# A hybrid attention and mLSTM layer on eight cores: projections that follow the modulation chunk by chunk, moved statistics, a reordered head of the scans and a reordered last head pair

## The chip, the cores and the metric

The kernel runs on the 8 cores of one Trainium2 chip, one sample of the batch on each; the cores exchange nothing. The metric is the device time of one execution in microseconds (us), which is that of the slowest core. Before the change its median over three runs is 630.89 us (630.86 to 631.74).

## What is computed

Each sample has 2048 latent tokens and 256 context tokens of width 1024. One layer is applied:

```
h  = layer_norm(x) * g + b;   hc = layer_norm(ctx) * g + b
u  = h * (1 + scale) + shift           # from silu(c) @ w_ada; context tokens use c_ctx
q_a, kv_a, k_r, z_a, x_m, o_m, z_m = split(u @ w_in)
q, k, v = low-rank projections of rms_norm(q_a), rms_norm(kv_a); rotary part on q and k_r
att = softmax(q k^T / sqrt(96)) v      # 8 heads, 2048 queries, 2304 keys
xc  = silu(conv3(x_m));  mLSTM over xc, x_m in both directions, 4 heads, from the context's state
hb  = layer_norm(sigmoid(o_m) * (h_fwd + h_bwd)) * mh_g + skip * xc
y   = concat(att * silu(z_a), hb * silu(z_m)) @ w_out
out = layer_norm(ALPHA * h + gate * y) * ln_g + ln_b
```

## The kernel before

Every engine has its own program; they meet by semaphores and at two block barriers. So there are three stages.

**Front (L199 to L661).** The tokens are 18 tiles of 128 rows, loaded in order by SP into six buffers (`load`, L207); loads 6 and up wait for the second half of the weights wxm (L215) and then for the normalisation that frees their buffer. VectorE takes each tile's statistics (`statistics(i)`: tiles 2i and 2i+1, L523) and normalises tiles 0 to 9; GpSimd normalises tiles 10 to 17 (L263). TensorE transposes them (`transposes`, L317), ScalarE copies them into uT (`gather`, L458), and VectorE multiplies and adds the modulation in place, in blocks: block 0 is the 256 context tokens, blocks 1 to 4 have 512 tokens. `modulate(j)` (L541) is eight instructions, one for each 128 rows of the 1024 features (a chunk), and only the last of them raises v_uT. `project(j)` on TensorE (L330) waits for v_uT at j + 1, then computes four features f of eight matmuls, which run over the same chunks k. Each result is copied to xmT, f 0 and 2 by ScalarE, f 1 and 3 by VectorE (`x_feature`, L605); convolution (L353), silu (L499), values (L378), gates (L366) and keys (L381) follow. PSUM results go through a ring of four banks in the order of the list `groups` (L148). VectorE's order around block 1 is written out by hand (L631 to L643). GpSimd also prepares the residual of tiles 12, 13, 10 and 11 (FRONT_MADE, L296), waiting for the last modulation (v_uT at 5); SP writes them out (L228).

**Scans (L783 to L1195).** 36 chunks of 128 tokens, 18 backward and then 18 forward. The generator `plan()` interleaves "state", "qk" and "out" of the chunks with its 82 projections, spread by their costs, and every engine walks the same plan. Its beginning is: tables, projections 0 to 3 (kv and kr of block 0, its statistics, kv of block 1), state 0, qk 2, state 1, qk 3, projection 4 (kr of block 1), state 2, projection 5 (q of block 1), out 2. `weigh(n)` on GpSimd (L803) makes the weighted values of chunk n, which TensorE's state matmuls (L951) read; VectorE updates the state (L1141, L1144). A kr projection is multiplied on VectorE with the rotary tables `rope` (L1096), which SP loads at the start (L789). WBb, the 1 MB of weights for the projections za (from number 27 on), is GpSimd's first DMA (L801). SP also writes the gate vector out transposed, in 4-byte pieces (L790), and later loads `rope2` (L793).

**Attention (L1427 to the end).** 16 head pairs P (four pairs of heads, four blocks of queries) of 18 slots each; a slot is a score of two matmuls (L1653), one exponential of ScalarE (L1725) and a product (L1669). A planner (L1268 to L1387) puts all other work at times counted in slots: `put(table, at, step)`, one table for TensorE (pe), VectorE (ve) and GpSimd (po), each sorted by time. Among it are key projections of the pairs 1 to 3 (evacuated at L1764), spread into KA by SP (L1448 to L1463), and the output projection (op, L1677) with its LayerNorm on VectorE (oadd L1870, bn L1875, odev L1883, ofin L1890). Output tiles 0 to 11 go through the slots; the last four through `tail` matmuls and `last(lt)` (L1829) behind the last exponential. Pair 2's keys are copied to their second buffer in one transfer and then in part back to the first in another (L1460, L1463), and the scores of pair 2 wait for these in turn.

## Time and profile before

| | us |
|---|---|
| median of three runs | 630.89 |
| the profiled execution | 636.4 |
| its span, first to last instruction, slowest core (6) | 634.9 |
| spans of the other cores | 623.6 to 628.2 |
| TensorE, VectorE, ScalarE, GpSimd busy on core 6 | 537.6, 437.0, 441.1, 298.4 |
| first matmul of the scans, core 6 | 134.1 |
| first exponential of the attention, core 6 | 325.7 |

All rows below are of core 6 unless they name another. Times are counted from the first instruction of the core. In a timeline a row is one or more instructions of a line (x8 is eight of them): start, length, engine, line, operation, result and sources, and in square brackets how long the engine had been idle before it and what ended that. A name can be an older one of the same memory: `rope` also stands for wxm and raw, `extra` for the rotary tables, `ycatT` for w_ada, `wkv` for one of the buffers PT. Busy times of matmuls overlap.

### The profile page before, as it was taken

Reading aid. Unit: us, or ns where it says so; the run is one execution under the profiler, and the core shown is the slowest. Engines: PE = TensorE matmul, PEld = TensorE weight load, DVE = VectorE, ACT = ScalarE, POOL = GpSimd, SP = SyncE. Lnnn points to the kernel's source line nnn. Section 1 sums busy time; section 2 is a strip of 40 time slices with the busy share of each in tenths; the row PEclk is TensorE's granted clock in tenths of the full one; section 3 lists DMA queues with packets and bytes.
Section 4 is the critical chain, followed back from the end, with each engine's and each line's share of the span. In section 5 each row is a group of like instructions: output and inputs, shape, how many; then the busy total and the mean of one; then the engine's idle time right before and its main releaser. Section 6 shows DMA issues by size and latency. Waiting matters only on the chain. (4 is left out here: it accounts for less than half of the span.)

```text
span 634.9 us, 16358 instructions; the slowest of 8 cores (623.6 to 634.9 us)
## 1 busy us (share of the span) xinstructions
PE 537.6 (85%) x5503; PEld 317.5 (50%) x5503; DVE 437.0 (69%) x1165; ACT 441.1 (69%) x641; POOL 298.4 (47%) x317
## 2 busy tenths in 40 slices
PE   0249489984886999999999899999999999999893
PEld 0235345562443555555555565555555555555551
DVE  1745864233787664778777875577878877788677
ACT  2031555542565764566679999999999999999862
POOL 5000266943343653131102357866776666666524
PEclk9967799978999999999999999999999999999997
DMA  8996387259200854000037633202233212112014
GB/s 168 201 162 206 137 183 123 99 63 43 42 1 2 137 34 67 2 1 2 2 76 151 126 68 107 68 2 69 100 102 101 68 58 79 66 38 68 34 35 165
DMA packets 40592, 51.68 MB, mean 81 GB/s; under 512 B 9952, under 2 KB 31456, under 8 KB 40384
## 3 DMA queue, kind: packets, MB, share of 16 engines
q1 hardware_dynamic: 24640, 36.51, 20.2%
q0 software_dynamic: 15872, 14.14, 17.0%
q8 instruction: 46, 0.75, 0.5%
q14 instruction: 34, 0.28, 0.2%
HBM read 50.90 MB, written 10.49 MB: 97 GB/s over the span
## 5 line engine op out<-in xcount | busy, mean ns | idle before, releaser
L1725 ACT ACTIVATE PT<-pair 128x1024 bf16<-128x1024 f32 x245 | 237.0, 1037 | 7.2 <-PE pair L1653 5.6
L1653 PE MATMUL pair<-Qh,Kn 128*128 128x512 bf16 x432 | 128.3, 378 | 4.1 <-DMA Kn<-Kn 2.0
L1669 PEld LDWEIGHTS pair<-VA,PT 128*128 128x128 bf16 x1960 | 87.4, 97 | 45.0 <-issue 0.5
L1669 PE MATMUL pair<-VA,PT 128*128 128x65 bf16 x1960 | 95.5, 193 | 0.0
L1677 PE MATMUL pair<-wout,ycatT 128*128 128x512 bf16 x256 | 71.0, 379 | 0.7 <-DVE uT L1783 0.7
L809 POOL TENSOR_TENSOR Vw<-Vtm,wt 128x516 bf16<-128x516 bf16 x36 | 38.1, 1062 | 68.4 <-PE pair L961 63.9
L1039 ACT ACTIVATE Cs<-Cst,Et 128x129 bf16<-128x129 f32 x128 | 41.0, 396 | 14.8 <-DVE Cst L1144 14.8
L337 PE MATMUL pair<-uT,rope 128*128 128x512 bf16 (+1 forms) x160 | 37.3, 400 | 11.4 <-DVE uT L546 11.2
L1725 ACT ACTIVATE wkv<-pair 128x1024 bf16<-128x1024 f32 x43 | 44.8, 1042 | 1.0 <-PE pair L1653 0.8
L1653 PE MATMUL pair<-Qh,Kh 128*128 128x512 bf16 x144 | 42.7, 378 | 2.3 <-PEq L783 1.1
L1653 PEld LDWEIGHTS pair<-Qh,Kn 128*128 128x128 bf16 x432 | 32.5, 97 | 23.2 <-issue 7.1
L1144 DVE SCALAR_TENSOR_TENSOR Cst<-Cst,Et,pair 128x129 f32<-128x129 f32 x136 | 38.0, 342 | 7.2 <-PE pair L951 7.2
L926 PE MATMUL pair<-uT,WBa 128*128 128x512 bf16 (+1 forms) x144 | 36.1, 400 | 5.5 <-ACT rope L1006 4.2
L822 POOL TENSOR_TENSOR wq<-rope 128x512 bf16<-128x512 f32 (+1 forms) x13 | 13.3, 1021 | 43.0 <-ACT rope L1006 38.4
L1526 POOL TENSOR_TENSOR ycatT<-uT 128x512 bf16<-128x512 f32 x16 | 18.9, 1181 | 29.2 <-DVE uT L1783 29.2
L267 POOL TENSOR_SCALAR stats<-stats 128x2 f32<-128x2 f32 x4 | 0.8, 192 | 67.3 <-DVE stats L531 67.2
L1774 DVE TENSOR_TENSOR Qh<-pair,rope 128x512 bf16<-128x512 f32 x30 | 20.6, 687 | 16.6 <-PE pair L1630 16.6
L337 PEld LDWEIGHTS pair<-uT,rope 128*128 128x128 bf16 x160 | 17.2, 110 | 29.3 <-issue 15.1
L912 PE MATMUL pair<-WBa,uT 128*128 128x512 bf16 x128 | 30.2, 379 | 0.5 <-ACT uT L1018 0.5
L489 ACT ACTIVATE xmT<-pair 128x512 bf16<-128x512 f32 (+1 forms) x10 | 5.6, 559 | 36.0 <-PE pair L337 36.0
L1135 DVE TENSOR_TENSOR S0m<-pair,tri_b 128x512 bf16<-128x512 f32 x32 | 22.0, 689 | 12.1 <-PE pair L945 11.6
L926 PE MATMUL pair<-uT,WBb 128*128 128x512 bf16 x128 | 30.2, 379 | 0.1
(268 smaller groups left out, 1182.6 us busy)
## 6 DMA issues: line engine op xcount, KB each, us to landing
ycatT<-w_ada POOLq DMA_DIRECT2D x6, 1024.0 KB, 22.0
extra<-x SPq DMA_DIRECT2D x6, 512.0 KB, 10.2
Kh<-x SPq DMA_DIRECT2D x6, 512.0 KB, 11.0
out<-uT SPq DMA_DIRECT2D x12, 256.0 KB, 2.6
uT<-x SPq DMA_DIRECT2D x10, 256.0 KB, 3.1
out<-xcT SPq DMA_DIRECT2D x10, 256.0 KB, 2.5
qnT<-x SPq DMA_DIRECT2D x4, 512.0 KB, 5.2
WBb<-w_in POOLq DMA_DIRECT2D x2, 1024.0 KB, 19.9
```

The source lines that it names most:

```text
L337: m = eng.matmul(bk[:, 0:N], lhsT=wxm[:, k, f * 128:(f + 1) * 128], rhs=uT[:, k, t0:t0 + N], start=(k == 0), stop=(k == 7))
L809: eng.tensor_tensor(out=Vw[n % 2][:, :, 0:129], in0=Vtm[:, ti, :, 0:129], in1=wt[:, dd, ti, :].unsqueeze(2).to_broadcast([128, 4, 129]), o ...
L912: m = eng.matmul(bk[:], lhsT=uT[:, k, t0 + f * 128:t0 + f * 128 + 128], rhs=W[:, k, :], start=(k == 0), stop=(k == 7))
L926: m = eng.matmul(bk[:, 0:N], lhsT=W[:, k, :], rhs=uT[:, k, t0:t0 + N], start=(k == 0), stop=(k == 7))
L1039: m = eng.activation(out=Cs[(n + 1) % 2][:, h, 0:129], in_=Cst[:, h, 0:129], func=AF.Copy, scale=Et[:, dd, ti, h:h + 1])
L1135: eng.tensor_tensor(out=S0m[n % 2][:], in0=bX.rearrange("p (h t) -> p h t", t=128), in1=tri_b[:, dd, :].unsqueeze(1).to_broadcast([128, 4, ...
L1144: m = eng.scalar_tensor_tensor(out=Cst[:, h, 0:129], in0=Cst[:, h, 0:129], scalar=Et[:, dd, ti, h:h + 1], in1=pupd[:, h, 0:129], op0=ALU.m ...
L1653: m = eng.matmul(SC[pair_no(g)][:, 512 * k:512 * k + 512], lhsT=KA[hp][a][:, kt * 128:kt * 128 + 128], rhs=Qh[a][:], start=True, stop=True)
L1669: m = eng.matmul(ACC[:, t, 0:65], lhsT=PT[slot_no(g)][:, k, 128 * t:128 * t + 128], rhs=VA[:, kt, 2 * hp + a, 0:65], start=(kt == 0 and t ...
L1677: m = eng.matmul(bk, lhsT=ycatT[:, k, j * 128:j * 128 + 128], rhs=wout[:, k, 512 * hf:512 * hf + 512], start=(k == 4 and j < 12), stop=(k ...
L1725: eng.activation(out=PT[slot_no(g)].rearrange("p k t -> p (k t)"), in_=SC[pair_no(g)][:], func=AF.Exp, scale=ATT_SCALE).then_inc(a_exp, 1)
L1774: m = eng.tensor_tensor(out=Qh[a][:], in0=bk, in1=rope2[:, qs], op=ALU.mult)
```

## The change

In the front each of the eight instructions of a modulation raises v_uT, and in `project` the first feature waits ahead of each of its matmuls for its own chunk. `statistics(3)` (tiles 6, 7) is taken ahead of `x_feature(1, 1)` instead of behind it, `statistics(4)` (tiles 8, 9) stays between `x_feature(1, 1)` and `x_feature(1, 3)`. ScalarE ends the front with one Exp on a small tile.

In the scans WBb is issued by GpSimd behind projection 5 and behind the landing of the rotary tables; SP's gate write stands behind its wait for the last q normalisation; `weigh(1)` moves ahead of projection 3's squaring; VectorE normalises what is due ahead of state 0.

In the attention the keys of pair 2 are evacuated to pair 3's first buffer and sent from there to both of their own, with the rotary rows of the first buffer copied once pair 1's keys have left it. The last head pair and the tail are reordered: mix 15 leaves the slots 13 to 14 of the last pair for its end, the output steps of tile 11 come earlier, and its last additions come ahead of the four `last` steps.

```diff
@@ front
-                e.wait_ge(v_uT, 5)
+                e.wait_ge(v_uT, 40)
...
             def project(j):
                 t0, N, c0 = xcols(j)
-                e.wait_ge(v_uT, j + 1)
...
                     for k in range(8):
+                        if f == 0:
+                            e.wait_ge(v_uT, 8 * j + k + 1)
                         m = eng.matmul(bk[:, 0:N], lhsT=wxm[:, k, f * 128:(f + 1) * 128], rhs=uT[:, k, t0:t0 + N],
...
+            e.wait_ge(a_scc, 1)
+            eng.activation(out=cc[:], in_=cc[:], func=AF.Exp, scale=0.0).then_inc(a_scc, 1)
...
                 for c in range(8):
-                    m = eng.tensor_scalar(out=uT[:, c, t0:t0 + N], in0=uT[:, c, t0:t0 + N],
...
-                m.then_inc(v_uT, 1)
+                    eng.tensor_scalar(out=uT[:, c, t0:t0 + N], in0=uT[:, c, t0:t0 + N],
...
+                                      op0=ALU.mult, op1=ALU.add).then_inc(v_uT, 1)
...
             x_feature(0, 3)
+            statistics(3)
             x_feature(1, 1)
-            statistics(3)
             statistics(4)
             x_feature(1, 3)
@@ scans: SP, GpSimd, VectorE
+            e.wait_ge(v_nrm, n_q(4))
             eng.dma_start(out=gate_d.rearrange("(c p) -> p c", p=128), in_=ada[:, 16:24, 0], allow_slow_non_contiguous=True).then_inc(d_gsc, 16)
-            e.wait_ge(v_nrm, n_q(4))
...
-            eng.dma_start(out=WBb[:], in_=win_v[:, :, C_ZA:C_ZA + 512]).then_inc(d_watt, 16)
...
                 if what == "state":
-                    if n + 1 < NC:
+                    if 0 < n < NC - 1:
                         weigh(n + 1)
                 elif what == "proj":
                     if n == 3:
                         weigh(0)
+                        weigh(1)
                     project(n)
+                    if n == 5:
+                        for a in range(2):
+                            e.wait_ge(d_rope[a], 16)
+                        eng.dma_start(out=WBb[:], in_=win_v[:, :, C_ZA:C_ZA + 512]).then_inc(d_watt, 16)
...
                 elif what == "state":
+                    if n == 0:
+                        while normed <= 2:
+                            normalise(normed)
+                            normed += 1
                     state(n)
@@ attention: the planner, last head pair and tail (T = 290.2)
-            todo.append((13.2, 14.1, "mix", 15))
+            todo.append((18.2, 18.9, "mix", 15))
...
-            put(po, p0 + 14.5, "mix", 15)
+            put(po, p0 + 19.5, "mix", 15)
...
-                           ((9.3, (4, 5, 6)), (10.3, (7, 0)), (12.3, (1, 2, 3)))):
+                           ((10.3, (4, 5, 6)), (11.3, (7, 0)), (12.3, (1, 2, 3)))):
...
-            put(ve, p0 + (13.0 if last else 15.5), "oadd", j, 0)
+            put(ve, p0 + (12.65 if last else 15.5), "oadd", j, 0)
...
-                           ((15.3, (4, 5, 6)), (16.3, (7, 0)), (17.3, (1, 2, 3)))):
+                           ((14.3, (4, 5, 6)), (15.3, (7, 0)), (16.3, (1, 2, 3)))):
...
-    for at, *what in ((0.1, "oadd", 11, 1), (4.0, "bn", 11, 1), (5, "last", 0), (6, "odev", 11, 0), (7, "odev", 11, 1), (8, "last", 1),
-                      (9, "ofin", 11, 0), (10, "ofin", 11, 1), (11, "last", 2), (12, "last", 3)):
+    for at, *what in ((-2.9, "oadd", 11, 1), (-2.6, "bn", 11, 1), (-0.5, "odev", 11, 0), (-0.4, "odev", 11, 1), (1, "ofin", 11, 0),
+                      (3.1, "ofin", 11, 1), (5, "last", 0), (8, "last", 1), (11, "last", 2), (12, "last", 3)):
...
-    put(po, T + 6, "ors", 11)
+    put(po, T - 1.2, "ors", 11)
@@ attention: SP, TensorE's score, VectorE's evacuation of keys
+            e.wait_ge(d_ka[0], 32)
+            for lo in (64, 96):
+                eng.dma_start(out=KA[2][0][lo:lo + 32, :], in_=Kh[0][64:96, :]).then_inc(d_kn[1], 16)
             e.wait_ge(d_gsc, 16)
...
-            for i in range(1, 3):
+            e.wait_ge(v_aux, ano["k", 2, 4] + 1)
+            for a in range(2):
+                eng.dma_start(out=KA[2][a][0:64, :], in_=KA[3][0][64 * a:64 * a + 64, :]).then_inc(d_ka[1], 16)
+            for i in range(2, 3):
...
-                    if P == 1:
-                        e.wait_ge(d_ka[0], 32)
-                        e.wait_ge(d_kn[0], 64)
+                    if P < 3:
+                        e.wait_ge(d_ka[P - 1], 32)
+                        e.wait_ge(d_kn[P - 1], 64)
...
-                    if hp == 2:
-                        e.wait_ge(d_ka[0], 32)
-                    m = eng.tensor_copy(out=KA[2 if hp == 1 else hp][0][:, t0:t0 + N], in_=bk[:, 0:N])
+                    if hp > 1:
+                        e.wait_ge(d_ka[hp - 2], 32)
+                    m = eng.tensor_copy(out=KA[min(hp + 1, 3)][0][:, t0:t0 + N], in_=bk[:, 0:N])
```

## Rows read from the trace of the kernel before

**Rows 1.** Spans and mean granted clock of the cores

```profile
core 1: 628.2 us, clock 0.974
...
core 6: 634.9 us, clock 0.963
```

**Rows 2.** Timeline, front, blocks 0 and 1 (start us, us, engine line operation)

```profile
46.60 4.72 DVE L546 TENSOR_SCALAR uT<-uT,AB 128x256 bf16<-128x256 bf16 x16 [0.25 <-DVE AB L599]
...
49.00 13.40 PE L337 MATMUL pair<-uT,rope 128*128 128x256 bf16 x64 [4.75 <-DVE uT L546]
...
65.03 0.67 DVE L608 CAST xmT<-pair 128x512 bf16<-128x512 f32 x1
...
65.84 0.49 PE L353 MATMUL pair<-xmT,dcw 128*128 128x256 bf16 x3 [2.46 <-DVE xmT L608]
```

**Rows 3.** DMA issues in 50.5:52.0 (tile 9) and 79.1:81.2 (tile 17), us to landing

```profile
extra<-x SPq DMA_DIRECT2D x1, 512.0 KB, 10.6
...
Kh<-x SPq DMA_DIRECT2D x1, 512.0 KB, 10.9
```

**Rows 4.** Timeline, front, blocks 2 and 3

```profile
74.32 2.65 DVE L546 TENSOR_SCALAR uT<-uT,AB 128x512 bf16<-128x512 bf16 x8
...
77.23 6.03 PE L337 MATMUL pair<-uT,rope 128*128 128x512 bf16 x16 [4.74 <-DVE uT L546]
...
91.71 2.65 DVE L546 TENSOR_SCALAR uT<-uT,AB 128x512 bf16<-128x512 bf16 x8
...
94.62 3.61 PE L337 MATMUL pair<-uT,rope 128*128 128x512 bf16 x16 [1.69 <-DVE uT L546]
```

**Rows 5.** Stretches of the front: busy PE, PEld, DVE, ACT, POOL, clock, DMA, GB/s

```profile
53.00:54.00 1.00, 1.00 (x6) 0.73 (x5) 0.10 (x1) 0.00 (x0) 0.00 (x0) 0.50 1.09 213
...
55.00:56.00 1.00, 1.00 (x9) 0.61 (x7) 0.40 (x1) 0.00 (x0) 0.00 (x0) 1.00 1.00 307
```

**Rows 6.** Timeline, head of the scans

```profile
133.91 1.28 ACT L981 ACT_TABLE_LOAD   x1 [2.18 <-PEq L199]
...
147.05 0.59 PE L951 MATMUL pair<-Vw,Ktm 128*128 128x129 bf16 x4 [4.22 <-POOL Vw L809]
...
147.86 3.16 PE L926 MATMUL pair<-uT,WBa 128*128 128x512 bf16 x8
...
151.32 1.89 PE L926 MATMUL pair<-uT,WBa 128*128 128x512 bf16 x8
...
154.88 0.69 DVE L1096 TENSOR_TENSOR Kh<-pair,extra 32x512 f32<-32x512 f32 x1 [5.94 <-DMA extra<-rope]
```

**Rows 7.** Core 7: first rotary product (L1096), landing of its tables; core 6: landing of WBb

```profile
146.81 0.69 DVE L1096 TENSOR_TENSOR Kh<-pair,extra 32x512 f32<-32x512 f32 x1 [2.37 <-PE pair L926]
...
DMA to landing us min/median/max: 3.3/5.1/7.0
...
DMA to landing us min/median/max: 31.0/31.0/31.0
```

**Rows 8.** Stretches of the scans, columns as in rows 5

```profile
170.00:190.00 20.00, 15.33 (x122) 8.61 (x122) 18.02 (x44) 12.23 (x29) 8.41 (x8) 1.00 0.00 1
...
230.00:250.00 20.00, 20.00 (x144) 11.21 (x143) 9.44 (x30) 10.60 (x25) 7.94 (x8) 1.00 0.50 52
```

**Rows 9.** Timeline of ScalarE, attention, start of the third head pair

```profile
362.09 3.85 ACT L1725 ACTIVATE PT<-pair 128x1024 bf16<-128x1024 f32 x4 [1.38 <-PE pair L1653]
```

**Rows 10.** Timeline, the last slots and the tail

```profile
603.16 1.94 ACT L1725 ACTIVATE PT<-pair 128x1024 bf16<-128x1024 f32 x2 [1.43 <-PE pair L1653]
...
613.08 10.74 PE L1677 MATMUL pair<-wout,ycatT 128*128 128x512 bf16 x49
...
616.28 2.42 DVE L1883 SCALAR_TENSOR_TENSOR uT<-uT,mvo,extra 128x512 f32<-128x512 f32 x2
...
627.15 1.29 DVE L1835 BATCH_NORM_STATS2 st6o<-pair 128x6 f32<-128x512 f32 x2
```

**Rows 11.** Groups of TensorE in 44:134: busy us, mean ns, idle before

```profile
L337 PE MATMUL pair<-uT,rope 128*128 128x512 bf16 x128 | 31.0, 401 | 6.6 <-DVE uT L546 6.4 <-ACT Ktm L477 0.2
```

More of the change, by code:

```diff
@@ L545, in modulate @@
                 for c in range(8):
-                    m = eng.tensor_scalar(out=uT[:, c, t0:t0 + N], in0=uT[:, c, t0:t0 + N],
-                                          scalar1=AB[:, jj, 0, c:c + 1], scalar2=AB[:, jj, 1, c:c + 1],
-                                          op0=ALU.mult, op1=ALU.add)
-                m.then_inc(v_uT, 1)
+                    eng.tensor_scalar(out=uT[:, c, t0:t0 + N], in0=uT[:, c, t0:t0 + N],
+                                      scalar1=AB[:, jj, 0, c:c + 1], scalar2=AB[:, jj, 1, c:c + 1],
+                                      op0=ALU.mult, op1=ALU.add).then_inc(v_uT, 1)
             def done(kind, j, f):
```

## The prediction

> **What bounds the kernel now.** The spans of the cores come first: the slowest, core 6, takes 634.9 us, the next 628.2 [rows 1]; the profiled execution took 636.4, 1.5 more than its span, and 5.5 more than the median of 630.89. What core 6 has to itself should therefore not be promised to the median. The timeline cut at the block barriers gives three stages: front to 133.6, scans to 324.3, attention to the end.
>
> Front: TensorE waits for VectorE whenever a block begins. Block 0's projection starts at 49.00 after 4.75 us of waiting, though its modulation began at 46.60 [rows 2]; block 2's starts 2.9 us after its modulation began, block 3's likewise [rows 4]. The fourth feature of block 0's convolution waits 2.46 us for a copy at 65.03 that stands behind both statistics [rows 2].
>
> Scans: TensorE waits 4.22 us for GpSimd's weighted values, then VectorE stands 5.94 us before the first rotary product until its tables land [rows 6]. After that nothing outside the core's engines enters: VectorE is busy 18.02 of 20 us in 170 to 190, TensorE 20.00 of 20 in 230 to 250 [rows 8]. The orders are fixed, so what the head saves should reach the end of the stage.
>
> Attention: ScalarE's exponentials run almost without a gap; 1.38 us are lost at the third head pair [rows 9], in the last slots 1.43 in one piece [rows 10] and some 1.2 beside it. The tail is VectorE's: its last statistics start at 627.15, though TensorE's last matmuls end at 623.8 (613.08 and 10.74) [rows 10].
>
> **Front, the sum.** Waiting per block of modulation lets block 0's first feature run beside the modulation. Its eight matmuls of 256 columns take 1.7 us at the lower level; the last chunk comes as before, so the feature ends 1.5 us earlier. The copy that held the convolution moves less than one might think: behind x_feature(0,3) come the statistics of tiles 6 and 7, then x_feature(1,1), then tiles 8 and 9. Tile 9's transfer, issued at 50.5, lands 10.6 us later, at 61.1 [rows 3], and its issue hangs on a weight load that the change leaves alone. One tile's statistics and the aggregation follow (1.6 us in all by the same instructions), so the copy starts at 62.7 instead of 65.03: 2.3 us. This is the clamp; without it the copy would go 4 us earlier. Block 2's modulation then starts at 72.0, its projection one instruction later (2.65 / 8 = 0.33): 72.4 against 77.23, 4.8 us [rows 4]. Part of that is lost again: tile 17, whose issue follows GpSimd's normalisation, took 10.9 us to land [rows 3], and block 3's modulation waits for its statistics in program order. It moves by the 2.3 us alone, to 89.4. Its first feature now ends with the last chunk, at 89.4 + 2.65 + 0.25 = 92.3, where it ended at 94.62 + 1.8 = 96.4 [rows 4]. Behind it TensorE sets the pace, so the front gives **4.1 us**. Ends: 1.5 (only the first feature) and 7 (both clamps open). The wait of GpSimd for 40 is the old wait for 5 in new units and costs nothing: it is met by the same eighth instruction of block 4.
>
> ScalarE's added Exp stands behind its last token copy, while the gate's 64 matmuls and VectorE's addition still run; they cover its load of 1.28 us [rows 6]. If that cover went, it would cost no more than it saves. Ahead of the scans it saves between 0 and 1.28; TensorE has a projection to run meanwhile, so I take 0.5 and count it in the next sum. By the Trainium skill ("ScalarE: Activation LUTs", What ACT_TABLE_LOAD costs) a switch of tables costs about 2.66 us, a drain of 1.38 included; the trace's row has the load's 1.28, and the sum by the page would be at most 1.4 us better.
>
> **Head of the scans, the sum.** GpSimd now weighs chunks 0 and 1 together ahead of a squaring that waited for ScalarE, and VectorE normalises before its first state. The state matmuls of chunk 1 go from 147.05 to 143.05: 4.0 of the 4.22, since they still need state 0's copy. The eight matmuls after them took 3.16 us at half rate behind that wait, 1.89 where there was none [rows 6]; without the gap I take 1.9, ending at 145.8. The rotary tables no longer share the queues with WBb (1 MB) and the gate's scatter, both issued later. Where they already had room they landed within 7.0 us, and VectorE waited for TensorE instead [rows 7]; so here by 141 to 144, no longer last. VectorE begins at 146.0 instead of 154.88: **8.9 us** on core 6. On a core like 7 the wait was 2.37 for TensorE and not 5.94 for a transfer [rows 6, 7]; there the head gives 3.6 less, 5.3. GpSimd's 1 us of issuing WBb and its wait for the tables come after project 5, when the tables have landed; behind them stand only weighings that wait for TensorE anyway. WBb took 31.0 us to land [rows 7]; from 150 this makes 181, and its first use stands 22 projections behind the issue, past the stretch to 190 [rows 8]. SP's scatter goes past rope2's loads only by half a microsecond of issue, with the next user of either over 70 us off. Ends of the head: 4.0 (the weighing alone) and 11 (more stretches back at full rate).
>
> **Attention, the sum.** The third pair's keys reach both buffers by two transfers at once, where one buffer took two in a row. That saves the 1.38 us [rows 9] less some crowding, as four rows more wait on one semaphore: **1.2**. SP now waits for d_ka[0] ahead of the gate row and gA; the scaling that needs them is over 10 us away and waits for wout anyway. Ends: 0 and 2.
>
> In the last slots the transposes of mix 15 leave the shared bank, which VectorE's residual held while TensorE stood: about 2 us of stall go. In the tail, odev, ofin and bn of tile 11 leave the stretch between the four last steps: 2.42 for the two odev [rows 10], as much for the two ofin of the same form, and 1.1. That is more than can be cashed, as TensorE's 49 matmuls then bound: the last statistics' second half would start at 623.85 instead of 627.8, 4.0 us. Two odev now stand ahead of the last end and may delay it by 0.6. Sum 2.0 + 4.0 - 0.6 = **5.4**; ends 2 and 7.
>
> **Total.** 4.1 + 8.9 + 1.2 + 5.4 = 19.6 us against this execution: 636.4 to 616.8. For the median I take the head at 5.3 in place of 8.9, as the lateness of the tables there is this core's: 16.0, so 614.9, rounded to 615.0.
>
> **Rivals.** *More full-rate time.* The granted clock was 0.50 at 53 us and 1.00 at 55 [rows 5]; block 2's 16 matmuls took 6.03 us, block 3's 3.61 [rows 4]. If shorter gaps keep the upper level, 2.4 us come back at block 2 and as much in the head: 610 to 612. For it: gaps halve. Against: tile landings swallow part.
>
> *The front is clamped.* The tile landings come later as loads shift, or the statistics in front of x_feature(1,1) hold that copy: the front gives 1.5 and the total is 617.5.
>
> *The head is swallowed.* VectorE, 90% busy behind it [rows 8], or ScalarE's raw copies re-form a queue; 4 us remain of 5.3 to 8.9, and with a tail that gives 2: 619 to 620.
>
> *Parts that do nothing.* The tail's steps are bound by the other chain (ScalarE, GpSimd's additions), so its reordering does not do what it says: 618.5.
>
> *Slower.* With a wait ahead of each matmul of every first feature, TensorE's activity is thinner just when a block starts: 0.21 us of matmul per 0.26 to 0.33 us of modulation. If the clock then stayed at the lower level, the front's projections, 31.0 us busy in their wide form and most of it at the upper level [rows 11], would take up to twice as long. From the point where 16 of those 31 us run at half rate, the change loses; all of them would give 640 to 646. Against it: the thin part is 2 to 2.7 us per block, and dense matmuls follow each time. The Trainium skill ("TensorE: Matmul & The Clock Gate", What's actually happening) has it that throttled is the default and activity lifts it, which speaks against spacing matmuls; by that rule the first block's gain would be 1.2, not 1.5.
>
> **How the numbers follow.** Forecast as summed, 612.5 to 617.5: 0.50. More full rate, 609.5 to 612.5: 0.16. Front clamped: 0.10. Head swallowed: 0.12. Tail without gain: 0.09. Slower: 0.02. Next to no effect: 0.01. A measurement of this kernel tells about 0.2%, 1.3 us, from no change. Range 609.5 to 620.5: from the upper ends of front and head to two terms at their lower ends. Faster 0.97, same 0.01, slower 0.02.
>
> **What would show it.** Right: in block 2 L337 starts 0.4 us behind L546 and not 2.9; x_feature(1,3) follows tile 9's landing; the wait of L951 for GpSimd falls under 0.5 us; L1096 waits for TensorE; ScalarE's waits at the third pair and in the last slots go; DVE L1835's last pair ends just behind the last L1677. Scans start about 4 us earlier, attention 9 to 13, the end 16 to 20. Wrong: a DMA still ahead of L1096, a granted clock of 0.50 throughout a projection, ScalarE waiting as long as before in the last slots, or attention starting earlier by 13 and the end by no more.

## The result and the profile after

The kernel after takes 624.03 us (median, 623.61 to 624.43), before 631.09 on the same chip: ratio 0.9878, 95% interval 0.9854 to 0.9901. That is 7.1 us less, where 16 were forecast; 624.03 lies above the range.

The profiled execution took 624.22 us. The spans of its cores first:

```profile
core 2: 615.6 us, clock 0.966
core 6: 618.9 us, clock 0.975
core 7: 622.4 us, clock 0.962
```

Core 6, the odd one of before [rows 1], is an ordinary core now, and core 7 is the slowest. Cut at the block barriers and at the first projection of the scans, one profiled execution of each kernel gives these means over the cores (in brackets the largest or, for the scans of before, the mean without core 6; the gains are taken before rounding):

| us | before | after | forecast gain | gain |
|---|---|---|---|---|
| start to scans | 131.0 (134.1) | 124.9 (127.1) | 4.1 | 6.1 |
| scans | 187.4 (186.8) | 182.4 | 5.3 | 4.9 (4.3) |
| attention to end | 308.9 | 312.0 | 6.6 | -3.1 |
| in it: ScalarE idle from 22 to 48 us, around the third head pair | 1.4 | 8.5 | 1.2 | -7.1 |
| last exponential to end | 27.3 | 24.8 | 3.4 | 2.5 |

So the front gave more than forecast, the head of the scans about 1 us less, and the attention lost 3 us where it was to gain 6.6.

**Front.** The timeline of core 7 in the kernel after (columns as in [rows 2]):

```profile
45.00 4.73 DVE L549 TENSOR_SCALAR uT<-uT,AB 128x256 bf16<-128x256 bf16 x16 [0.25 <-DVE AB L601]
45.49 12.51 PE L338 MATMUL pair<-uT,rope 128*128 128x256 bf16 x64 [2.85 <-DVE uT L549]
56.23 1.28 DVE L531 BATCH_NORM_STATS2 st<-qnT 128x6 f32<-128x512 f32 x2 [1.91 <-DMA qnT<-x]
60.15 1.29 DVE L531 BATCH_NORM_STATS2 st<-extra 128x6 f32<-128x512 f32 x2 [0.55 <-DMA extra<-x]
71.44 2.65 DVE L549 TENSOR_SCALAR uT<-uT,AB 128x512 bf16<-128x512 bf16 x8
71.98 5.63 PE L338 MATMUL pair<-uT,rope 128*128 128x512 bf16 x16 [2.07 <-DVE uT L549]
85.36 2.65 DVE L549 TENSOR_SCALAR uT<-uT,AB 128x512 bf16<-128x512 bf16 x8
87.49 3.61 PE L338 MATMUL pair<-uT,rope 128*128 128x512 bf16 x16 [0.21 <-DVE uT L549]
```

The projection starts 0.5 us behind the modulation in blocks 0 and 2 (forecast 0.4 in block 2) and no longer 2.4 and 2.9 [rows 2, 4]. But VectorE waits for tiles 7 and 9 here (and 1.40 us for tile 6 at 53.03), and the modulation of block 2 starts at 71.44, no sooner than on this core before (71.28). On core 2, where the four tiles were there in time, the same rows read:

```profile
67.00 2.67 DVE L549 TENSOR_SCALAR uT<-uT,AB 128x512 bf16<-128x512 bf16 x8
67.88 5.11 PE L338 MATMUL pair<-uT,rope 128*128 128x512 bf16 x15 [3.17 <-DVE uT L549]
80.75 2.83 DVE L549 TENSOR_SCALAR uT<-uT,AB 128x512 bf16<-128x512 bf16 x8
```

Its scans start 6.6 us sooner than before, those of core 7 2.6.

Block 3 is another case. On core 7 its projection starts 2.1 us behind its modulation and waits only 0.21 us for it, as TensorE is still busy with block 2. What moved is the modulation itself: on this core before, the two blocks read

```profile
71.28 2.65 DVE L546 TENSOR_SCALAR uT<-uT,AB 128x512 bf16<-128x512 bf16 x8
87.25 2.65 DVE L546 TENSOR_SCALAR uT<-uT,AB 128x512 bf16<-128x512 bf16 x8
```

From block 2's modulation to block 3's it took 16.0 us and takes 13.9 (means over the cores 16.2 and 13.7).

**Head of the scans**, core 7. The rotary product waits 0.92 us for TensorE and for no transfer, 12.6 us into the stage; it was 17.1 on this core before and 20.8 on core 6 [rows 6, 7]. The state matmuls wait for VectorE, no more for GpSimd. ScalarE's added Exp has its own table load at the end of the front, but the load at the start of the scans is still there, and as long as before [rows 6]:

```profile
124.74 1.28 ACT L520 ACT_TABLE_LOAD   x1
126.89 1.28 ACT L987 ACT_TABLE_LOAD   x1 [0.65 <-PEq L199]
137.05 0.39 PE L957 MATMUL pair<-Vw,Ktm 128*128 128x129 bf16 x4 [0.72 <-DVE Cst L1147]
139.66 0.69 DVE L1102 TENSOR_TENSOR Kh<-pair,extra 32x512 f32<-32x512 f32 x1 [0.92 <-PE pair L932]
```

**Third head pair**, core 7. The keys of a head pair are copied by SP, and wout, the 2 MB of weights of the output projection, is loaded by GpSimd. The two rows are the gate row (`gate_t`, from gate_scratch) and `gA` (from rows), 512 KB each. First the timeline of ScalarE and TensorE, to be held against [rows 9]:

```profile
351.84 1.02 ACT L1741 ACTIVATE PT<-pair 128x1024 bf16<-128x1024 f32 x1 [7.35 <-PE pair L1669]
...
350.68 1.01 PE L1669 MATMUL pair<-Qh,Kn 128*128 128x512 bf16 x2 [7.12 <-DMA Kn<-Kn]
```

Then what the queues were given (SPq and POOL rows of the timeline) and, from the DMA view of 323 to 352, the KB and the median time from issue to landing:

```profile
318.68 1.38 SPq L1463 DMA_DIRECT2D Kn<-Kn  x2
323.39 1.16 SPq L1466 DMA_DIRECT2D Kn<-Kh  x2
323.88 0.97 POOL L1594 DMA_DIRECT2D wout<-w_out  x1 [3.68 <-DMA Kn<-Kn]
324.65 0.52 SPq L1468 DMA_DIRECT2D uT<-gate_scratch  x1
325.21 0.57 SPq L1469 DMA_DIRECT2D uT<-rows  x1
333.85 1.12 SPq L1472 DMA_DIRECT2D Kn<-Kn  x2
```

```profile
wout<-w_out POOLq DMA_DIRECT2D x1, 2048.0 KB, 23.6
Kn<-Kn SPq DMA_DIRECT2D x2, 288.0 KB, 15.4
uT<-gate_scratch SPq DMA_DIRECT2D x1, 512.0 KB, 17.5
uT<-rows SPq DMA_DIRECT2D x1, 512.0 KB, 23.4
```

The third pair's key copies, issued at 333.85, landed at 349.3, and gA, issued at 325.21, at 348.6. Before, on this core, the rows went out ahead of wout, and they landed in 5.3 and 6.4 us:

```profile
327.21 0.51 SPq L1455 DMA_DIRECT2D uT<-gate_scratch  x1
327.76 0.97 SPq L1456 DMA_DIRECT2D uT<-rows  x1
330.84 0.97 POOL L1578 DMA_DIRECT2D wout<-w_out  x1 [3.98 <-DMA Kn<-Kn]
```

The new wait of SP for the second pair's copies ends together with GpSimd's; SP then issues two rotary rows first, so the gate row leaves 0.8 us behind wout.

**Tail**, core 7:

```profile
599.27 2.31 DVE L1899 SCALAR_TENSOR_TENSOR uT<-uT,mvo,extra 128x512 f32<-128x512 f32 x2
601.50 0.17 DVE L1809 RECIPROCAL rd<-pair 128x4 f32<-128x4 f32 x1
602.88 0.38 PE L1627 MATMUL pair<-ident_b,Ot 128*128 128x128 bf16 x4 [1.93 <-DVE Ot L1816]
604.82 10.74 PE L1693 MATMUL pair<-wout,ycatT 128*128 128x512 bf16 x49
615.67 0.70 DVE L1851 BATCH_NORM_STATS2 st6o<-pair 128x6 f32<-128x512 f32 x1 [0.26 <-PE pair L1693]
```

As forecast, TensorE sets the pace: the last statistics wait 0.26 us for it and start 0.1 us behind the last matmul, where they started 3.3 us behind it (core 6) [rows 10]. But the two odev (L1899) stand ahead of the last end of a head pair (L1809 to L1816), and TensorE waits 1.93 us for it. ScalarE's stalls in the last slots fell from 2.8 to 0.8 us, the 2.0 of the forecast.

### The profile page after: what moved, and what is told of

Read it like the earlier page. It is cut to its first block, busy times and chain, and to the rows that moved or that the text cites. A ratio compares the mean times of both kernels' runs of the same rounds, so it can differ in the third digit from the quotient of the medians.

```text
span 622.4 us, 16398 instructions; the slowest of 8 cores (615.6 to 622.4 us)
## 1 busy us (share of the span) xinstructions
PE 538.0 (86%) x5503; PEld 317.8 (51%) x5503; DVE 434.2 (70%) x1165; ACT 442.5 (71%) x643; POOL 296.6 (48%) x317
## 4 chain that ended last, share of the span: by engine, by line
PE 39%; ACT 6%; DMA 3%; issue 1%; DVE 1%; DVEq 0%; ACTq 0%; SPq 0%
PE pair L1669 17%; PE pair L1685 9%; PE pair L1693 9%; ACT PT L1741 6%; DMA Kn<-Kn 3%; PE pair L1646 2%; PE pair L1627 1%; PE pair L1632 1%; PE pair L1623 0%; DVE uT L1899 0%; DVEq L1437 0%; DVE uT L1799 0%; ACT L1735 0%; DVE st6o L1891 0%; DVE st6o L1851 0%
## 5 line engine op out<-in xcount | busy, mean ns | idle before, releaser
L1741 ACT ACTIVATE PT<-pair 128x1024 bf16<-128x1024 f32 x245 | 237.2, 1040 | 13.6 <-PE pair L1669 11.6
L1669 PE MATMUL pair<-Qh,Kn 128*128 128x512 bf16 x432 | 130.0, 383 | 9.2 <-DMA Kn<-Kn 7.1
L1669 PEld LDWEIGHTS pair<-Qh,Kn 128*128 128x128 bf16 x432 | 32.9, 97 | 28.7 <-issue 12.6
L338 PE MATMUL pair<-uT,rope 128*128 128x512 bf16 (+1 forms) x160 | 36.0, 382 | 5.4 <-DVE uT L549 5.1
L932 PE MATMUL pair<-uT,WBa 128*128 128x512 bf16 (+1 forms) x144 | 33.9, 382 | 5.1 <-ACT rope L1012 3.8
L1790 DVE TENSOR_TENSOR Qh<-pair,rope 128x512 bf16<-128x512 f32 x30 | 20.6, 686 | 17.6 <-PE pair L1646 17.6
L918 PE MATMUL pair<-WBb,uT 128*128 128x512 bf16 x128 | 31.5, 390 | 0.0
L1693 PEld LDWEIGHTS pair<-wout,ycatT 128*128 128x128 bf16 x256 | 21.5, 97 | 16.0 <-issue 0.2
L462 ACT ACTIVATE uT<-pair 128x1024 bf16<-128x1024 bf16 x18 | 17.4, 1022 | 16.7 <-PE pair L325 16.7
```

The source lines that it names most:

```text
L338: m = eng.matmul(bk[:, 0:N], lhsT=wxm[:, k, f * 128:(f + 1) * 128], rhs=uT[:, k, t0:t0 + N], start=(k == 0), stop=(k == 7))
L918: m = eng.matmul(bk[:], lhsT=uT[:, k, t0 + f * 128:t0 + f * 128 + 128], rhs=W[:, k, :], start=(k == 0), stop=(k == 7))
L932: m = eng.matmul(bk[:, 0:N], lhsT=W[:, k, :], rhs=uT[:, k, t0:t0 + N], start=(k == 0), stop=(k == 7))
L1669: m = eng.matmul(SC[pair_no(g)][:, 512 * k:512 * k + 512], lhsT=KA[hp][a][:, kt * 128:kt * 128 + 128], rhs=Qh[a][:], start=True, stop=True)
L1693: m = eng.matmul(bk, lhsT=ycatT[:, k, j * 128:j * 128 + 128], rhs=wout[:, k, 512 * hf:512 * hf + 512], start=(k == 4 and j < 12), stop=(k ...
L1741: eng.activation(out=PT[slot_no(g)].rearrange("p k t -> p (k t)"), in_=SC[pair_no(g)][:], func=AF.Exp, scale=ATT_SCALE).then_inc(a_exp, 1)
```

## The experiments

Times are given as ratios to the kernel before on the same chip, as the chips differ by over 1%. Stages are means over the cores of one profiled execution; "idle" is ScalarE's idle time around the third head pair, as in the table (1.4 before, 8.5 after), and the landings are counted from the issue, one value for each core. In the diffs, parentheses and "..." stand for code told in words or left out.

**The third pair.** Three theories: the order in SP's queue (1), wout's 2 MB (2), the new scheme for the keys itself (3). Unless said otherwise a run is the kernel after with one thing changed.

```diff
-            (gate_t, gA behind the rotary rows of KA[2][0])
+            (gate_t, gA right behind the copies to KA[1])
```

> The kernel after, with the gate row and gA (512 KB each) issued right behind the first pair's key copies, as before, instead of behind the wait for these copies and the rotary rows; wout (2 MB) stays where the change brought it. Theory 1, the key copies of the third pair (issued at 333.85 and landed 15.4 us later) stand behind these two rows in SP's queue: the rows start 5 to 6 us sooner, the copies land within 8 us, the wait of TensorE and ScalarE at the third pair falls from 7 to at most 2 us, and the time is 616 to 619 us. Theory 2, wout takes the transfer engines from everything that is issued while it runs: the copies still take 12 us or more and the time is within 1.5 us of 624. Theory 3, the new scheme (both copies at once, four rotary rows more) is itself slow: as theory 2.

Measured: 0.973 (0.9681 to 0.9779), 616.1 us; the copies land in 8.2 to 8.9 us, the stage is 304.0 us, ScalarE idle 0.7. The copies are a little over the 8 us expected, the rest is as theory 1 has it. So far theory 1; 3 is out, as the new scheme is in this kernel.

```diff
-            (gate_t, gA behind the rotary rows of KA[2][0])
+            (gate_t, gA behind the copies to KA[2])
```

> The kernel after, with the gate row and gA issued behind the third pair's key copies. Theory 1 (the rows are ahead of the copies in SP's queue): nothing stands ahead of the copies, they land within 5 us as the second pair's did (3.8), the wait goes, and the time is 615 to 618, unless GpSimd's scaling then waits for the row. Theory 2 (wout alone): wout still runs when the copies are issued, they take 12 us or more, and the time is 622 to 626. Theory 3 (the scheme itself): as theory 2.

0.9764 (0.9694 to 0.9835). Copies 7.5 to 9.5 us, not the 5 of theory 1: wout alone beside them costs that much, and nearly nothing of it is felt (idle 1.2, stage 304.6).

```diff
-            put(po, 14, "wout", 0)      # waits for d_ka[0]
+            put(po, 26, "wout", 0)      # waits for d_ka[1]; scalings later
...
```

> The kernel after, with wout issued by GpSimd behind the arrival of the third pair's key copies, and the eight scalings of wout moved to the head pairs 3 to 5, as wout lands later. The reading is the landing of the copies; the scalings may cost some us of their own behind it. Theory 1 (the rows are ahead in SP's queue, wout or not): the copies take 12 us or more, the wait at the third pair stays above 4 us. Theory 2 (wout): the copies land within 6 us and the wait is at most 1.5 us. Theory 3: as theory 1.

0.9814 (0.9771 to 0.9856). Copies 3.7 to 4.1 us, idle 0.6, though the rows were still ahead of them: they had landed in 4 to 9 us, ahead of the copies' issue. So theory 1 alone is wrong too; the rows hold the copies up only because wout has made the rows slow. The stage is 309.4 us: with the late scalings ScalarE stands 2.7 to 3.7 us in one wait some 86 us into the attention, which gate_rows_first does not have.

> The kernel after without its part on the keys: the third pair's keys go by two copies one after the other, the gate row and gA are issued right behind the second pair's copies. Everything else of the change stays, so wout is issued at the same point, some 10 us into the attention. Theory 1 (order in SP's queue): the rows are out first, the two hops take 4 to 8 and 3 us, the wait at the third pair is 1 to 4 us, and the time is 617 to 621. Theory 2 (wout, which is issued early because the second pair's copies landed early): the first hop is slowed as now, the second follows, the wait is 9 us or more and the time 625 to 628. Theory 3 (the new scheme itself): the wait is 1.4 us as before the change and the time 616 to 618.

This is the kernel after with the three hunks on the keys taken out. 0.979 (0.9738 to 0.9842), stage 305.7, idle 2.5. With rows first, the new scheme has 304.0 and 0.7. The scheme brings 1.7 us against the old one in the same surroundings, in which the old one idles 2.5 us (0.2 to 5.5 from core to core). Against the kernel before, with 1.4, the idle time falls by 0.7, where 1.2 were forecast.

```diff
                     e.wait_ge(d_ka[0], 32)
+                    (gate_t, gA, taken out of SP's program)
                     eng.dma_start(out=wout[:], ...)
```

> The kernel after, with the gate row and gA issued at the same moment as now (some 14 us into the attention), but by GpSimd just ahead of wout, so that nothing but the rotary rows and the key copies is left in SP's queue. Queue theory (the third pair's copies stand behind the rows in SP's own queue, which works in order): the copies land within 10 us, the wait at the third pair is at most 3 us, the attention stage is 304 to 306 us long and the time is 616 to 619 us. Sharing theory (3 MB of rows and wout fill the transfer engines, and the copies get their part of them whatever the queue): the copies still take 13 us or more, the stage 310 us or more, the time 622 to 626.

0.9779 (0.9741 to 0.9816), stage 303.6, copies 7.7 to 9.1. It looks like the queue theory, but the rows also went ahead of wout and landed in 5 to 9 us, so they were gone before the copies were issued. To separate the two, ScalarE issued them:

```diff
-            (gate_t, gA, in SP's program)
...
+                if g == 14:
+                    (waits for d_ka[0], d_gsc; gate_t, gA)
```

> The kernel after, with the gate row and gA issued at the same moment as now (some 15 us into the attention, wout being under way), but by ScalarE, so that they are in a queue of their own. Queue theory (the key copies are late because the rows stand ahead of them in SP's queue): the copies land within 10 us of their issue, the wait at the third pair is 0 to 3 us, and the attention stage is 304 to 307 us long, ScalarE's two issues included. Sharing theory (the transfer engines divide themselves over all that is under way): the rows take 15 us or more as now and the copies 13 us or more, the stage is 310 us or longer.

0.9795 (0.9751 to 0.9838), stage 305.5, copies 8.5 to 9.4. Again inconclusive: ScalarE reached this point 0.4 us ahead of wout, and the rows took 5 to 11 us. One exponential later (g == 15) the rows are issued behind wout:

> As gate_rows_scalar, with the two rows issued by ScalarE one exponential later, so some 0.6 us behind wout as in the kernel after. Queue theory (what delays the copies is that the rows, slowed by wout, stand ahead of them in SP's queue): the rows take 14 us or more, the copies, alone in SP's queue, land within 10 us, and the attention stage is 305 to 306 us long. Sharing theory (once wout is ahead, everything issued behind it is slow, in whichever queue): rows 14 us or more and copies 13 us or more, the stage 310 us or longer. Third outcome, a queue of ScalarE is served better than SP's: the rows land in 5 to 11 us though they are behind wout.

0.9767 (0.9703 to 0.9831), stage 305.3, idle 0.8. gA took 14.5 to 23 us; the gate row 7 to 16, on most cores less than the 14 expected. Issues and landings on its core 1:

```profile
324.19 0.97 POOL L1591 DMA_DIRECT2D wout<-w_out  x1 [3.72 <-DMA Kn<-Kn]
324.69 0.40 ACTq L1741 DMA_DIRECT2D uT<-gate_scratch  x1
325.12 0.57 ACTq L1742 DMA_DIRECT2D uT<-rows  x1
335.26 1.12 SPq L1469 DMA_DIRECT2D Kn<-Kn  x2
```

```profile
wout<-w_out POOLq DMA_DIRECT2D x1, 2048.0 KB, 24.4
uT<-gate_scratch ACTq DMA_DIRECT2D x1, 512.0 KB, 12.4
uT<-rows ACTq DMA_DIRECT2D x1, 512.0 KB, 21.9
```

gA is in flight until 347.0, past the copies' landing at 343.9 (issued at 335.26, 8.6 us). In another queue a slow row costs the copies next to nothing (8.9 us in the mean, 8.5 in gate_rows_first); in SP's own the two cost them 6 us (15.1). That ScalarE's queue also served the gate row better than SP's did is not excluded: there it took 14 to 18 us, though it was issued only 0.2 to 0.3 us later behind wout. By the Trainium skill ("DMA: Bandwidth & Descriptors", Queues, rings and completion order) each DMA engine takes the descriptors of one ring in order, and SP has one ring on each; these runs agree (8.0 to 10.6 us against 14.2 to 15.5).

```diff
             e.wait_ge(d_ka[0], 32)
+            (d_gsc, gate_t, gA)
             (rotary rows of KA[2][0])
-            (d_gsc, gate_t, gA)
```

> The kernel after with the gate row and gA issued right behind the wait for the second pair's copies and ahead of the rotary rows: 1.2 us sooner than in the kernel after and so 0.5 us ahead of wout for the first of them, all in SP's queue. Order theory (what is issued ahead of wout goes first, whichever queue): the gate row lands within 9 us, the copies within 10, the wait at the third pair is at most 3 us and the stage 304 to 306 us long. Rival (only a place well ahead of wout helps, or one not in SP's queue): the rows take 14 us or more, the copies 13 or more, the stage 310 us or longer.

0.9772 (0.9722 to 0.9822), stage 304.2, idle 0.9. The gate row is issued 0.4 us ahead of wout, gA in the same moment. Its core 1:

```profile
319.26 0.41 SPq L1466 DMA_DIRECT2D uT<-gate_scratch  x1
319.69 0.99 POOL L1594 DMA_DIRECT2D wout<-w_out  x1 [3.70 <-DMA Kn<-Kn]
319.71 0.51 SPq L1467 DMA_DIRECT2D uT<-rows  x1
```

```profile
uT<-gate_scratch SPq DMA_DIRECT2D x1, 512.0 KB, 4.6
uT<-rows SPq DMA_DIRECT2D x1, 512.0 KB, 6.5
```

Exchanging two pairs of lines, 1.2 us of issue, takes the rows from 14 to 23 us down to 5 to 9 and gives 8 us of the stage back.

**The front.**

> The kernel before with the front's part of the change alone (waits for the modulation chunk by chunk, statistics of tiles 8 and 9 between the two feature copies). Theory A, the stages add: from the start of the first block's projection to the scans' first projection, 85 to 86 us become 77.5 to 82, so the time falls by 3.5 to 7 us, to 624 to 627.5; the scans and the attention keep their lengths. Rival: the front's gain of the whole change came partly from the transfers that the scans' head moved out of the way (WBb's 1 MB is issued only 12 us before the scans), then the front alone gives less than 3 us. Rival 2: what the front gains is lost at the scans' head, as VectorE then waits longer there for its tables (5.94 us before): the scans' stage grows by 2 us or more and the time stays above 628.

Here, and in head_alone and tail_alone below, the kernel before has that part of the change alone; in no_chunk_waits and statistics_back the kernel after has a part taken back. 0.9902 (0.9865 to 0.9938); 125.0 us to the scans, as in the whole change (124.9), and scans of 186.3. The front's gain is its own and is handed on. (On this chip the attention took 309 to 322 us from core to core in kernels that leave it as it was; only the other stages and the tail are read there.)

```diff
+                e.wait_ge(v_uT, j + 1)
...
-                        if f == 0:
-                            e.wait_ge(v_uT, 8 * j + k + 1)
```

> The kernel after with the projections waiting for a whole block's modulation again; the statistics stay moved. Means over the cores, from the span's start to the scans' first projection: before 131.0 us, after 124.9. Forecast's view (of the first block's 1.5 and the later blocks' 2.3 from the chunk waits, and 2.3 from the moved statistics, only the last reaches all blocks): the scans start 1.5 to 3 us later than in the kernel after, 126.5 to 128, and the first projection of block 0 at 47.5 instead of 45.5. Rival, the chunk waits are nearly all of it: 130 or later. Rival, they are only cosmetic since TensorE's later blocks catch up: within 1 us of 124.9.

0.9993 (0.9973 to 1.0013); 128.3 us to the scans, 3.3 more than after, just above the 126.5 to 128 of the forecast's view and well below the first rival's 130. The time rose by more than this stage explains. The spans show where: over its ten executions the mean of the cores is 4.4 us below the kernel before on the same chip (622.7 against 627.1), but the slowest core only 0.5 (628.4 against 628.9), and the time goes by that one. What spreads the cores stays open. Block 3's modulation starts 16.5 us behind block 2's again.

```diff
-            statistics(3)
             x_feature(1, 1)
+            statistics(3)
             statistics(4)
```

> The kernel after with the statistics of tiles 6 and 7 and of 8 and 9 in the order of before (both behind the copy of the second block's second feature as it was). Forecast's view: the copy comes later by the statistics ahead of it, 2.3 us, and every later block with it: the scans start 2 to 3 us later than 124.9 (mean over the cores). Rival, with the chunk waits in place the projections of blocks 2 and 3 no longer hang on that copy: within 1 us of 124.9, and the time within 1 us of 624.

0.992 (0.9889 to 0.995); 125.7 us to the scans, 0.8 more than after: for this stage the rival. Its other half, a time within 1 us of the kernel after, is not met by the middle value (0.9878 there), though the intervals overlap. The largest of its cores is even 0.4 lower than after. Block 3's modulation starts 13.6 us behind block 2's, as in the kernel after, so that gain belongs to the chunk waits. Of 6.1 us the chunk waits bring 5.3 by themselves, the moved statistics 2.7 by themselves and 0.8 on top. Core 7 of this kernel starts block 2 sooner than core 7 of the kernel after:

```profile
69.92 2.65 DVE L549 TENSOR_SCALAR uT<-uT,AB 128x512 bf16<-128x512 bf16 x8
```

**The head of the scans.**

> The kernel before with the head of the scans alone (both first chunks weighed together, norms ahead of the first state, WBb and the gate's scatter issued later, ScalarE's Exp ahead of the scans). Theory A, the stages add: the scans' stage shrinks by 4 to 5.5 us, the time falls by as much, to 625.5 to 627. Rival: as the front is as late as before, WBb's later issue and the table load gain nothing and only the weighing's 4 us at TensorE return, of which some is lost later: 2 to 3 us, 628 to 629.

0.995 (0.9913 to 0.9988); scans 182.7, as after: the stage shrinks by 4.1 to 4.7 us, as theory A has it. The time, 0.8 to 5.6 us less, can't tell theory A from its rival. The first rotary product comes at 12.0 us instead of 17.1 to 17.6.

> The kernel after with WBb (1 MB) issued at GpSimd's start and the gate's scatter ahead of the wait for the norms, as before; the weighing of both first chunks and VectorE's earlier norms stay. Theory A, the weighing alone makes the head: the first rotary product waits for TensorE and starts 12 to 13 us into the scans as in the kernel after, and the stage is 182 to 183 us long; only on single cores a transfer comes last. Theory B, with TensorE 5 us sooner the tables are now what comes last on most cores: the first rotary product waits for a transfer and starts 14 us or later into the scans, and the stage is 184 us or longer, so the time is 1 to 4 us above the kernel after.

0.9939 (0.9912 to 0.9965). Scans 188.0, longer than before (186.8 without core 6): theory B, on some cores, which wait for the tables again, as core 5:

```profile
147.28 0.69 DVE L1099 TENSOR_TENSOR Kh<-pair,extra 32x512 f32<-32x512 f32 x1 [8.47 <-DMA extra<-rope]
```

But three cores had their product at 12.1 us and still stages of 185.9 to 188.0. On one of them, core 7, TensorE stands still later, 30 us into the stage:

```profile
152.74 0.22 PE L963 MATMUL pair<-Vw,S0m 128*128 128x129 bf16 x1 [4.63 <-ACT Cs L1042]
```

In the kernel after, this product runs ahead of that step of ScalarE, so the releaser named is not the cause. WBb landed at 152.4, 29.5 us behind its issue, and a 16 KB transfer of instructions that core 7 of the kernel after makes 13 us into the stage came 28 us into it. So the wait may be for code that came late while WBb was loaded; no run tests this. The later transfers are a condition of this head, not an extra for core 6.

**The tail.**

> The kernel before with the order of the last slots and the tail alone. Theory A: 2.0 us of ScalarE's stalls go in the last slots and 2.6 us in the tail (27.3 to 24.7 us from the last exponential to the end), so the time is 4.6 us less, 626.0 to 626.8. Rival, the forecast's term: 5.4 us, 625.5 or less. Rival, the tail is bound by the chain of ScalarE and GpSimd's additions: 2 us, 629.

0.9926 (0.9889 to 0.9963), 4.7 us; 24.7 us from the last exponential to the end, as theory A has it. The interval of the time alone, 2.4 to 7.1 us, would also hold the 5.4 of the forecast.

The next run has the rows first, as gate_rows_first, and this:

```diff
-    (-0.4, "odev", 11, 1), (1, "ofin", 11, 0), (3.1, "ofin", 11, 1)
+    (0.8, "odev", 11, 1), (3.05, "ofin", 11, 0), (3.1, "ofin", 11, 1)
```

> The kernel after with the gate row and gA issued first (as in gate_rows_first, 616.1 us), and one of the two odev of tile 11 and both its ofin behind the last end, the first odev left ahead of it. Theory A, the tail is TensorE's from the last end on, and the end waits for the two odev ahead of it (2.31 us): the last reciprocal comes 1.15 us sooner, TensorE's 49 matmuls and the end of the kernel 1.1 us sooner, 614.5 to 615.5. Rival, VectorE has no room behind the end (its four last steps take 3.2 of every 3.45 us): the odev and ofin, 1.9 us more behind the end, make it the bound and nothing is gained or up to 1 us lost, 616 to 617.

0.976 (0.9702 to 0.9818). Against gate_rows_first nothing can be told by the time, as the two ran on different chips, but the last exponential now stands 23.4 us ahead of the end (23.3 to 23.7 on all cores), and no longer 24.7. Two more runs, both on one chip, have the rows issued by GpSimd, with this order of the tail and without it:

> The rows issued by GpSimd ahead of wout, and one of the two odev of tile 11 and both its ofin behind the last end. From the last exponential to the end 24.7 us became 23.4 in rows_first_one_odev, so the time is 1.3 us below gate_rows_gpsimd_again and 10 us below the kernel after, about 614 where before takes 631. If that shortening was given back elsewhere, it equals gate_rows_gpsimd_again.

> The same kernel as gate_rows_gpsimd, for a comparison on one chip with the one above: 0.978 of before, the last exponential 24.7 us ahead of the end, the attention stage 303 to 304 us long.

0.9746 (0.9715 to 0.9776) and 0.9749 (0.9709 to 0.9789). The last exponential stands 23.3 and 24.7 us ahead of the end; the 1.4 us are plain in the profile and too small for these intervals. Core 4 of the first:

```profile
593.96 0.74 DVE L1899 SCALAR_TENSOR_TENSOR uT<-uT,mvo,extra 128x512 f32<-128x512 f32 x1
594.62 0.18 DVE L1809 RECIPROCAL rd<-pair 128x4 f32<-128x4 f32 x1
596.15 0.38 PE L1627 MATMUL pair<-ident_b,Ot 128*128 128x128 bf16 x4 [0.51 <-DVE Ot L1816]
```

TensorE waits 0.51 instead of 1.93 us. This kernel is 2.5% under before, where the change alone is 1.2% under it; by the time it is not told apart from the one without the new tail.

## Where the prediction failed

**The step that failed** is the one on SP in the attention: that the wait for d_ka[0] ahead of the gate row and gA costs nothing, as the scaling that needs them is over 10 us away and waits for wout anyway, with the ends 0 and 2 for the third pair. It asked who needs the rows and not what is queued behind them. The wait moved the first of them from 3.6 us ahead of wout (core 7) to 0.8 us behind it, where they took 14 to 23 us, and the third pair's keys stood behind them in SP's queue: a loss of 7.1 us where a gain of 1.2 was forecast. These 8.3 us are nearly all of the 9 that were missed; the other misses, below, are smaller and partly cancel. None of the rivals named it, and the range had no end for it, as I put the lower end at 0 without a reason that excluded a loss. With the rows ahead of wout (gate_rows_first, gate_rows_gpsimd, gate_rows_sp_sooner) the whole kernel stands at 0.973 to 0.978, that is 614 to 617 us, the likeliest case of the forecast. That it comes so near is in part luck, as the front gave 2 us too much and the other stages gave too little.

**Front**, forecast 4.1: the mechanism of the chunk waits was right, two terms had the wrong size. The mean gain is 6.1 us, 2.6 on core 7 and 6.6 on core 2. Block 3's modulation was held to move by the 2.3 us of the copy alone; it moved by 5.5 (mean), since VectorE's last copy ahead of it waits for TensorE's projection of block 2, which the chunk waits bring sooner. The 1.8 us counted behind it, for block 3's own first feature, came to 0.6, as TensorE is late there by itself. I took the tile landings of one core as given; they shift from core to core by as much as the moved statistics bring. On core 7 that step brought nothing, as VectorE waits for the tile instead; block 3 kept its gain, since tile 17 did not come last on any core. The kernel's time goes by its slowest core, so part of the mean is not cashed.

**Head**, forecast 5.3 on an ordinary core: 5.0 at the rotary product (17.1 to 12.0 or 12.6, forecast 11.9) and 4.3 to 4.9 at the stage's end. The weighing, the norms and the end of waiting for the tables are as forecast. That what the head saves reaches the end was right but for 0.7 us. On core 6, 9.2 us against 8.9. The 0.5 us for ScalarE's Exp, said to be counted in this sum, is none of its terms, and it was worth nothing: the load at the start of the scans is still made, 1.28 us as before, and VectorE's first step waits 1.73 us for ScalarE in both kernels.

**Last slots and tail**, forecast 5.4: 2.0 of 2.0 in the slots, 2.5 of 3.4 in the tail. The odev ahead of the last end cost 1.4 us at least, as the one that was moved shows, and not 0.6.

Of the rivals, more full-rate time gave little: between 60 and 80 us, around block 2, the mean granted clock was 0.81 before and 0.84 after (means over the cores), on core 7 0.83 and 0.74, on core 2 0.83 and 0.91. In the head the eight matmuls behind the weighing took 1.89 us, as the sum had it. The rival on the slower side did not occur either: the mean granted clock of the cores is 0.961 to 0.980 before and 0.962 to 0.975 after.

## What to carry over

When a wait or a transfer is moved in a queue, list what is behind it in that queue and what other large transfer it now meets, and look for the first item that someone waits for; the user of the moved transfer itself may be far away and safe. A wait that releases two queues at once makes a race: the order of the next issues, to half a microsecond, can decide it. And a moved step that is fed by transfers should be costed on several cores, not on one alone.

## What was not expected of the hardware

A 512 KB row, sent to all 128 partitions, landed in 4.5 to 7.5 us when it was issued 0.4 us ahead of a 2 MB load, and in 14 to 18 us when it was issued 0.8 us behind it, while the load took 21 to 24 us either way. In between, the second row landed in 6.5 to 9 us when it was issued with the load, and the first in 7 to 16 us from ScalarE's queue 0.5 to 0.6 us behind it. Issued 11 us into the load, behind the key copies (gate_rows_last), both took 9 to 13 us. By the Trainium skill ("DMA: Bandwidth & Descriptors", Queues, rings and completion order) the engines take turns between queues, packet by packet; by that alone I would expect an order that differs by 1.2 us to change little. The measurement decides here; why a start just ahead of the load is worth so much stays open.

Of the two odev in the tail (128x512, f32, on VectorE, core 7 of the kernel after), the first took 0.74 us and the second 1.65. GpSimd's mix ran from 599.50 to 601.03: it began in the middle of the first, which took no longer, and the second ended 0.55 us behind its end. Where one odev stood behind the mix, it took 0.74.
